# Reading the modulation weights as 64 tiles of 32 contiguous rows in place of 48 tiles of 128 strided rows

**Profiler page.** The page is one execution under the profiler, slowest core; times in us unless marked ns, Lnnn a source line. Parts: engine busy times, 40 slices in busy tenths (PEclk is TensorE's granted clock), DMA queues, the critical chain, the costliest instruction groups (busy, mean ns, idle before and its releaser), DMA issues. The chain is left out here.

```text
span 2169.9 us, 29236 instructions
## 1 busy us (share of the span) xinstructions
PE 1938.5 (89%) x11523; PEld 1480.9 (68%) x11523; DVE 760.4 (35%) x1337; ACT 737.8 (34%) x1028; POOL 1010.5 (47%) x784
## 2 busy tenths in 40 slices
PE   7779878999689897999887898999999997887998
PEld 5557654555367764554476686789988997767997
DVE  3553242111433133111244777821163114533112
ACT  3332321101333221000244545543464434444442
POOL 6326500000346620000274384088888886516886
PEclk9979998999899998999997998999999999998999
DMA  7535668999857668999952253056565654304662
GB/s 265 194 135 179 256 266 338 409 409 409 315 193 267 210 240 351 409 409 409 348 181 99 70 174 97 1 175 183 186 184 168 191 185 160 117 19 127 190 182 93
DMA packets 292613, 477.04 MB, mean 220 GB/s; under 512 B 16426, under 2 KB 196652, under 8 KB 286220
## 3 DMA queue, kind: packets, MB, share of 16 engines
q1 hardware_dynamic: 286508, 459.82, 59.9%
q10 hardware_dynamic: 5984, 15.53, 2.1%
HBM read 474.15 MB, written 1.15 MB: 219 GB/s over the span
## 5 line engine op out<-in xcount | busy, mean ns | idle before, releaser
L642 POOL TENSOR_TENSOR w_lo<-raw,w_hi 128x512 fp32r<-128x512 f32 x780 | 1010.3, 1331 | 1143.0 <-ACT w_hi L1418 1143.0
L709 PE MATMUL PS<-at_hi,w_hi 128*128 128x256 f32 x1680 | 486.8, 290 | 22.7 <-DVE at_lo L1931 18.8
L1418 ACT ACTIVATE w_hi<-raw 128x2048 fp32r<-128x2048 f32 x195 | 371.7, 1908 | 326.8 <-PE PS L711 317.5
L710 PE MATMUL PS<-at_lo,w_hi 128*128 128x256 f32 x1680 | 479.6, 285 | 0.0
L711 PE MATMUL PS<-at_hi,w_lo 128*128 128x256 f32 x1680 | 479.4, 285 | 0.0
L709 PEld LDWEIGHTS PS<-at_hi,w_hi 128*128 128x128 f32 x1680 | 326.9, 195 | 36.4 <-DVE at_lo L1931 16.9
L710 PEld LDWEIGHTS PS<-at_lo,w_hi 128*128 128x128 f32 x1680 | 327.0, 195 | 3.7 <-issue 2.6
L711 PEld LDWEIGHTS PS<-at_hi,w_lo 128*128 128x128 f32 x1680 | 326.7, 194 | 0.0
L709 PE MATMUL PS<-w_hi,at_hi 128*128 128x512 f32 (+1 forms) x480 | 191.6, 399 | 31.9 <-POOL w_lo L642 14.2
L710 PE MATMUL PS<-w_lo,at_hi 128*128 128x512 f32 (+1 forms) x480 | 187.1, 390 | 0.0
L711 PE MATMUL PS<-w_hi,at_lo 128*128 128x512 f32 (+1 forms) x480 | 186.8, 389 | 0.0
(11 more groups left out here) (309 smaller groups left out, 2543.8 us busy)
## 6 DMA issues: line engine op xcount, KB each, us to landing
raw<-ffn_w_gu SPq DMA_DIRECT2D x132, 512.0 KB, 4.9
raw<-ada_w SPq DMA_DIRECT2D x48, 1024.0 KB, 5.6
raw<-ffn_w_down SPq DMA_DIRECT2D x66, 512.0 KB, 4.0
raw<-l_e_up SPq DMA_DIRECT2D x48, 512.0 KB, 14.5
raw<-diff_w_in SPq DMA_DIRECT2D x48, 512.0 KB, 4.6
raw<-l_xkv SPq DMA_DIRECT2D x32, 512.0 KB, 4.8
w_plain_hi<-l_e_gate SPq DMA_DIRECT2D x32, 512.0 KB, 14.9
w_plain_lo<-l_e_gate SPq DMA_DIRECT2D x32, 512.0 KB, 15.2
```

Of the source, the lines that this page charges most:

```text
L642: ins = nc.gpsimd.tensor_tensor(w_lo[:, n % RING, part], raw[:, order_of(n) % RAW, part], w_hi[:, n % RING, part].bitcast(F32), ALU.subtract)
L709: pe.matmul(dst, s_hi, m_hi, start=first, stop=False)
L710: pe.matmul(dst, s_hi, m_lo, start=False, stop=False)
L1418: nc.scalar.activation(w_hi[:, n % RING, :], raw[:, s % RAW, :], ACT.Copy).then_inc(hi_done, 1)
```

**Old kernel.**

- median of 3 runs: 2173.55 us (2171.72 to 2178.8)
- profiled execution, its own time: 2171.72 us
- its span: 2169.9 us, 29236 instructions
- PE busy: 1938.5 us (89%)
- DVE / ACT / POOL busy: 760.4 / 737.8 / 1010.5 us
- mean granted TensorE clock: 0.946
- DMA: 477.04 MB, mean 220 GB/s

**Task.**

```python
D_MODEL = 1024
...
cond_lat = jax.nn.silu(c)
cond_ctx = jax.nn.silu(c_ctx)
for i in range(DEPTH):                       # DEPTH = 2
    mod = (cond_lat @ ada_w[i] + ada_b[i])[:, None, :]
    modc = (cond_ctx @ ada_w[i] + ada_b[i])[None, None, :]
    sh1, sc1, g1, sh2, sc2, g2 = jnp.split(mod, 6, axis=-1)
    csh1, csc1, cg1, csh2, csc2, cg2 = jnp.split(modc, 6, axis=-1)
    ...
```

**Change tried.** A tile of the modulation matrix is now 32 whole rows, one contiguous piece of 768 KB. Each row is cut in four pieces of 1536 columns, and the 128 pieces lie on the 128 partitions. Three matmuls of 512 columns write three column groups. The stationary side, `spread_c`, holds for every tile the 32 condition values, each repeated for its four pieces and masked so that each piece adds to an output row of its own (8 rows: 2 vectors by 4 pieces). It is made by a transpose, a silu, a selecting matmul and one masked multiplication on VectorE. There are 32 tiles for a layer, 64 in all, in place of 24 and 48; the schedule is scaled to that.

```diff
-N_SETUP = 25
+N_SETUP = 23
-MOD_TILES = 24
-MOD_BLOCKS = 3
+MOD_TILES = 32
+MOD_COLS = 1536
-ADA_USED = ([0, 0, 0, 0, 0, 0, 1] + [4, 5, 6, 6] + [10, 11, 11, 12, 12, 12, 12, 13] + [15, 16, 16, 17] + [20, 20, 21, 21]
-            + [26, 26, 27, 27, 28] + [30, 30, 30, 31] + [33, 34, 35, 35, 36, 36, 36, 37] + [39, 39, 40, 40] + [43, 43, 44, 44])
+ADA_USED = ([0, 0, 0, 0, 0, 1, 2] + [6, 7, 8, 9] + [14, 15, 15, 16, 16, 17, 17, 18] + [21, 22, 22, 23] + [27, 27, 28, 28]
+            + [35, 35, 36, 37, 38] + [40, 40, 41, 42] + [45, 46, 47, 47, 48, 48, 49, 50] + [53, 53, 54, 54] + [58, 58, 59, 59])
...
-        cond_in = sb("cond_in", [16, P])
+        cond_in = sb("cond_in", [64, 32])
+        cond = sb("cond", [32, 64])
+        select = sb("select", [P, P + 4])
-        cond = sb("cond", [P, KC, MOD_BLOCKS, 2 * MOD_BLOCKS])
+        spread_c = sb("spread_c", [P, MOD_TILES, 8])
-        mod_parts = [(c, n, slice(32 * n + MOD_BLOCKS * c, 32 * n + MOD_BLOCKS * (c + 1))) for c in range(2) for n in range(4)]
+        mod_parts = [(c, n, slice(32 * n + 4 * c, 32 * n + 4 * c + 4)) for c in range(2) for n in range(3)]
@@ mods_until (SyncE)
-                    b, k = divmod(i, KC)
-                    sp.dma_start(raw[:, s % RAW, :], ada[layer][k * P:(k + 1) * P, b * TILE:(b + 1) * TILE]).then_inc(raw_landed[s % RAW], 16)
+                    rows = ada[layer].rearrange("(i r) (g w) -> i (r g) w", r=32, g=4)
+                    sp.dma_start(raw[:, s % RAW, 0:MOD_COLS], rows[i]).then_inc(raw_landed[s % RAW], 16)
@@ mods (TensorE)
                 if 0 == c.get("ada") < end:
-                    pe.wait_ge(wb_freed, 6)
+                    pe.wait_ge(wb_freed, 7)
...
-                    b, k = divmod(a % MOD_TILES, KC)
-                    for n in range(4):
-                        ins = pe.matmul(mod_bank[32 * n:32 * n + 2 * MOD_BLOCKS, :], cond[:, k, b, :],
+                    for n in range(3):
+                        ins = pe.matmul(mod_bank[32 * n:32 * n + 8, :], spread_c[:, a % MOD_TILES, :],
                                         raw[:, s % RAW, n * 512:(n + 1) * 512], start=a % MOD_TILES == 0, stop=a % MOD_TILES == MOD_TILES - 1)
@@ condition, spread (TensorE; spread is called after the second dense tile pair of layer 0)
-                pe.transpose(bank[:, 0:16], cond_in[:, :], ident[0:16, 0:16]).then_inc(wb_full, 1)
+                pe.transpose(bank[0:32, 0:64], cond_in[:, :], ident[0:64, 0:64]).then_inc(wb_full, 1)
+
+            def spread():
+
+                pe.wait_ge(act_step, 1)
+                bank = wb_wait()
+                pe.matmul(bank[:, 0:64], select[0:32, 0:P], cond[:, :], start=True, stop=True).then_inc(wb_full, 1)
@@ fill (TensorE, inside attention of layer 0); the other calls of mods are scaled in the same way
                         if it < 12:
-                            mods(3 * (6 + (it + 1) // 4) // 4)
+                            mods(6 + (it + 1) // 4)
...
-                    mods(4)
+                    mods(6)
...
-                    mods(10)
+                    mods(14)
@@ ScalarE
-                    for b in range(MOD_BLOCKS):
-                        ins = nc.scalar.activation(cond[:, :, b, b::MOD_BLOCKS], own, ACT.Silu)
-                    ins.then_inc(act_step, 1)
+                    nc.scalar.activation(cond[:, :], bank()[0:32, 0:64], ACT.Silu).then_inc(act_step, 1)
@@ VectorE
+            D1(dve.tensor_copy(select[0:32, 0:P].rearrange("p (r g) -> p r g", g=4),
+                               ident[0:32, 0:32].unsqueeze(2).to_broadcast([32, 32, 4])))
+            D1(dve.tensor_reduce(select[:, P:P + 4], ident[:, :].rearrange("p (r g) -> p g r", g=4), AXX, ALU.add))
...
-                freed(dve.tensor_copy(hs[:, 0, 0:1], hs[:, 0, 0:1]))
+                full()
+                rep_c = bank()[:, 0:64].rearrange("p (c i) -> p i c", c=2).unsqueeze(3).to_broadcast([P, MOD_TILES, 2, 4])
+                own_g = select[:, P:P + 4].unsqueeze(1).unsqueeze(1).to_broadcast([P, MOD_TILES, 2, 4])
+                dve.tensor_tensor(spread_c[:, :, :].rearrange("p i (c g) -> p i c g", c=2), rep_c, own_g, ALU.mult)\
+                    .then_inc(wb_freed, 2)
+                dve.wait_ge(wb_freed, c.get("wb"))
@@ mod_sum (VectorE)
-                for n in range(4):
-                    rows = slice(32 * n, 32 * n + 2 * MOD_BLOCKS)
+                for n in range(3):
+                    rows = slice(32 * n, 32 * n + 8)
```

More of the change, by code:

```diff
@@ L112, in order_of @@
     return n + ADA_BEFORE[min(n, MOE_AT[1])]
-WB_FIRST = 109
+WB_FIRST = 110
 def wb_bank(n):
@@ L362, in build @@
         BAND = V[:, 0:2, :].rearrange("p a (g t) -> p a g t", g=4)
-        mod_parts = [(c, n, slice(32 * n + MOD_BLOCKS * c, 32 * n + MOD_BLOCKS * (c + 1))) for c in range(2) for n in range(4)]
-        mods_grid = mods_d.rearrange("c (l b n w) -> c l n b w", l=2, b=MOD_BLOCKS, n=4)
+        mod_parts = [(c, n, slice(32 * n + 4 * c, 32 * n + 4 * c + 4)) for c in range(2) for n in range(3)]
+        mods_grid = mods_d.rearrange("c (l g n w) -> c l n g w", l=2, g=4, n=3)
         mods_rows = mods_d.rearrange("c (l r p) -> l c r p", l=2, p=P)
@@ L389, in build @@
         gqa_in, gqa_out = A["gqa_w_in_2"][0], A["gqa_w_out_2"][0]
-        loads = [(cond_in[0:8, :], A["c_2"].rearrange("a (k p) -> (a k) p", p=P)),
-                 (cond_in[8:16, :], A["c_ctx_2"].rearrange("(k p) -> k p", p=P)),
+        loads = [(cond_in[0:32, :], A["c_2"].rearrange("a (i r) -> (a i) r", r=32)),
+                 (cond_in[32:64, :], A["c_ctx_2"].rearrange("(i r) -> i r", r=32)),
                  (ident[:, :], A["c_ident"]),
@@ L414, in build @@
             loads.append((gain_in[row:row + 1, :], gain[0:1, :]))
-        bias = A["ada_b_2"].rearrange("l (b n w) -> l n b w", b=MOD_BLOCKS, n=4)
+        bias = A["ada_b_2"].rearrange("l (g n w) -> l n g w", g=4, n=3)
         for _, n, rows in mod_parts:
@@ L566, in modulation_columns @@
                 sp.wait_ge(gs[layer]["used"], MOE_TILES)
-                sp.wait_ge(mod_out, 128 * (layer + 1))
+                sp.wait_ge(mod_out, 96 * (layer + 1))
                 for cnd in range(2):
@@ L628, in _ @@
             sp.wait_ge(out_done, 16)
-            sp.wait_ge(mod_out, 256)
+            sp.wait_ge(mod_out, 192)
         @block.gpsimd
@@ L1018, in cross @@
                     to_at(H, wait=False)
-                    mods(33)
+                    mods(45)
                     at_wait()
@@ L1022, in cross @@
                 gemm(2)
-                mods((15, 39)[layer])
+                mods((20, 52)[layer])
                 to_at(X, wait=False)
-                mods((15, 39)[layer])
+                mods((21, 53)[layer])
                 at_wait()
@@ L1046, in pv @@
                     ins.then_inc(o_full, 1)
-                attention(8, 1, scores, lambda i: 2, pv, lambda it: mods(((23, 54)[layer] + min((it + 1) // 2, 4)) * 3 // 4))
+                attention(8, 1, scores, lambda i: 2, pv, lambda it: mods((23, 54)[layer] + min((it + 1) // 2, 4)))
                 pe.wait_ge(y_freed, c.get("y"))
@@ L1051, in moe @@
             def moe(layer):
-                mods(MOD_TILES * layer + MOD_TILES - 1)
+                mods(MOD_TILES * layer + 31)
                 to_at(X, wait=False)
@@ L1079, in moe @@
                 pe.wait_ge(wb_freed, c.get("wb"))
-                pe.wait_ge(mod_ready, 4 * (layer + 1))
+                pe.wait_ge(mod_ready, 3 * (layer + 1))
                 if layer == 1:
@@ L1266, in _ @@
                     gemm(1)
+                    spread()
                     pe.wait_ge(tab_landed, 16 * 5)
@@ L1270, in _ @@
                     gemm(1, 256)
-                    mods(3)
+                    mods(5)
                     for t in range(NT):
@@ L1315, in _ @@
                     pe.wait_ge(fill_freed, 4)
-                    mods(8)
+                    mods(11)
                     for t in range(NT):
-                        mods(8 + t)
+                        mods(11 + t)
                         transpose_src()
@@ L1327, in _ @@
                         to_cols([H[:, t, 768 + j * P:768 + (j + 1) * P] for j in range(4)])
-                    mods(10)
+                    mods(14)
                     at_wait()
                 else:
-                    mods(25)
+                    mods(34)
                     to_at(X, wait=False)
                     columns(0)
-                    mods(26)
+                    mods(35)
                     head_gains()
                     gemm(1)
-                    mods(27)
+                    mods(36)
                     to_at(HL, wait=False)
@@ L1348, in _ @@
                         ins.then_inc(wb_full, 1)
-                    mods(28)
+                    mods(38)
                     at_wait()
@@ L1361, in _ @@
                     tile_end(ins)
-                    mods(30)
+                    mods(40)
                     at_wait()
@@ L1664, in mod_to_dram @@
             def mod_to_dram(layer):
```

(24 more changed lines are left out.)

**Predicted.** Where the change acts, the prediction took in-order, mostly busy TensorE as the bound, with the queue not full. 20 us more work less 4 and 4 us made 12 us slower: 2185 us, range 2172 to 2198.

**Outcome.** Change in run time: +0.63%.

| | before | after |
|---|---|---|
| median of 4 runs | 2173.49 us (2171.72 to 2178.8) | 2189.78 us (2185.16 to 2195.76) |
| span of the profiled execution | 2169.9 us | 2187.5 us |
| PE busy | 1938.5 us | 1962.1 us |
| mean granted TensorE clock | 0.946 | 0.945 |

The ratio after to before is 1.0063, 95% interval 1.0046 to 1.0082: slower by 13.7 us (0.0063 x 2173.5). The ratio rests on all 23 runs of the change, the table on four; its two medians differ by 16.3 us.

What follows compares the result with a forecast made beforehand.

Steps and rivals of the forecast that it cites:

- ledger: The forecast's sum over the modulation stretches: 20 us added TensorE work, minus 4 and 4 us, giving 12 us slower.
- A tile with three column groups costs the same two passes as one with four: Modulation matmuls on TensorE: column groups run side by side; four take 0.98 us, three should take the same two passes.
- 16 more tiles put 16 to 20 us on the path: Modulation matmuls on TensorE: 16 more tiles add 15.7 us at 0.98 each, or 20 us at the mean 1.26.
- Loads of 768 KB land 0.5 us earlier, which gives 4 us back over eight waits: TensorE's 24.9 us of waits for modulation tiles, in 8 places: smaller transfers land about 0.5 us earlier, saving 4 us.
- Some 4 us are hidden in waits for VectorE: Added TensorE units stand ahead of three waits for VectorE (11.6, 8.9, 7.1 us) and hide some 4 us there.
- The longer start is about neutral: Kernel start: one more matmul and two VectorE steps for the condition vector, fewer small loads; about no net cost.
- Strongest other side: contiguous reading lets the ring run ahead, 2163 us: Modulation loads: most of 24.9 us of waits go, added units vanish in VectorE waits; faster by over 0.3%, chance 0.12.

**Why the forecast's time came true and its reason did not.**

The forecast was 2185 us, slower by 12. Measured was a ratio of 1.0063, slower by 13.7 us. Its ledger was: 16 to 20 us for 16 more groups of two passes on TensorE (the sum took the 20), less 4 us for earlier landings, less 4 us hidden in waits for VectorE. That the two agree within 2 us is luck: the cost did not come from where the ledger put it.

**The main cause is the number of places that the modulation tiles take in the ring of four slots, 64 in place of 48.** Every tile, of modulation or of dense weights, takes one slot in turn. The runs show that the added places cost the time; how they do is shown in part. With bytes and full TensorE groups held at the values of the kernel before, and 16 loads of 4 KB put in as further places, on the change's schedule, the kernel took 2201.82 us, ratio 1.0134. With 48 places nothing that was tried came near: 16 added TensorE groups gave 1.0008, contiguous reads 1.0004, and the change's points at which tiles are due, scaled to 48 and rounded up, 0.9974. With 64 places nothing took the cost away: without the matmuls of 16 tiles 1.0067, with strided reads 1.0070, with the later due points of the kernel before 1.0114. So the 13.7 us are a net figure: the change also moved some tiles earlier, and with points as alike as whole tiles allow, 64 places cost 19 us (1.0063 against 0.9974) or 25 us (1.0114 against the kernel before).

Point by point:

- *A tile with three column groups costs the same two passes as one with four.* Right: 0.97 and 0.98 us.
- *So 16 more tiles put 16 to 20 us on the path.* This step failed. The size of the work was right: the modulation matmuls were busy 17 us longer (77.2, against 60.24), and all of TensorE 14.7 us up to the second router. But with the matmuls of 16 tiles taken out again the time stayed (2189.62 us), and 10.5 us of work became 11.4 us of idle time; with 16 groups added to the kernel before, it rose by 1.7 us (ratio 1.0008, 0.9994 to 1.0022). By these intervals some 5 us of the cost could still be work, not 16. TensorE does this work where it would wait anyway: taken out, it left 6.2 us more of waits for VectorE and 3.0 more for GpSimd's splitting of dense tiles; put in, it took up 5.2 us of waits for modulation tiles and 4.0 for VectorE. The ledger of busy and idle time (14.7 us more busy, 4.0 us less idle) fitted the forecast closely, and was not the cause. The Trainium skill (Perfetto Trace Analysis, Identifying the Most-Contended Engine) says that matmul busy time is a poor measure of how close TensorE is to its limit. No run here tests that; they show that it is no measure of what added work costs either (10.5 us less of it, and the same time).
- *Loads of 768 KB land 0.5 us earlier, which gives 4 us back over eight waits.* This failed too. The landing went from 5.6 to 5.3 us, the waits from 24.9 us in 8 places to 24.6 in 12: next to nothing came back, as there were more of them. With 48 places, loads of 768 KB did bring 4 us (2170.61 us, with a quarter of the bytes left out). The Trainium skill (DMA: Bandwidth & Descriptors, Anatomy of one DMA) splits the time of a transfer that GpSimd issues into some 2.0 us that do not scale and a part that grows with the bytes. These loads are issued by SyncE, and the trace agrees in kind only: loads of 4 KB among loads of 1 MB landed after 1.6 us at the least and 4.0 us in the median, those of 1 MB after 4.7 and 4.9 us. In the median a tiny load takes nearly as long to land as a full one.
- *Some 4 us are hidden in waits for VectorE.* The three waits did shrink, by 4.8 us (27.6 to 22.8). The term is too small: in the change, waits of all kinds hid the work of the 16 added groups almost wholly.
- *The longer start is about neutral.* Right: with the change's start and the later due points, the stretch that ended at 75.4 us before ended at 75.2 us.
- *Strongest other side: contiguous reading lets the ring run ahead, 2163 us.* Wrong in its premise: contiguous or strided made no difference, at 1 MB (ratio 1.0004) or at 768 KB (1.0070, against 1.0063 with contiguous tiles). Its other half, that the added units vanish in waits, is what the runs showed.

How the places cost: a load is issued when the tile four places ahead of it has been used, and issues go in program order. From 690 to about 840 us the issue of modulation tiles waited 53.2 us before (44.7 for GpSimd's splitting of dense tiles, 8.5 for TensorE's use of modulation tiles) and 75.8 us after (57.2 and 18.6). These are rows of the queue's waits, before and then after the change (L445 and L447 issue modulation tiles, L455 and L457 dense tiles, L538 and L540 expert weights):

```profile
SPq L445 <- POOL w_lo L642: 44.7, 6, 19.8
SPq L455 <- POOL w_lo L642: 41.7, 6, 16.4
SPq L538 <- PE PS L677: 13.6, 2, 9.0
SPq L445 <- PE PS L677: 8.5, 1, 8.5
```

```profile
SPq L447 <- POOL w_lo L644: 57.2, 8, 19.8
SPq L457 <- POOL w_lo L644: 40.2, 5, 12.7
SPq L447 <- PE PS L678: 18.6, 3, 10.6
...
SPq L540 <- PE PS L678: 0.7, 1, 0.7
```

The dense loads waited about as long as before, and the expert loads less (0.7 us after, 13.6 and a further 1.8 before): they came later because the modulation tiles ahead of them had waited. So these rows show how the experts lost their lead, 27.3 us before and 16.3 after. They do not show the 10.7 us that had gathered by the router of the second layer (827.9 to 838.6 us), 6.8 of them by the router of the first: the stretch from 691.6 to 838.6 us is as long as its counterpart before (147.0 us). The next 2.8 us came in the experts behind it, where the queue ran at 409 GB/s without the pause of before, and the stage ended 13.5 us later; most of the 2.8 us is longer busy time of TensorE for the same matmuls (268.9 and 271.4 us). The same stage was 2.6 to 3.0 us longer in every profile with 64 places, and at most 0.1 us longer in every one with 48. In the first layer, where the lead stayed at 27 us, the expert stage cost nothing more.

Open: how the 10.7 us divide over single turns is not shown; each wait shifts the next. With 48 loads of 1 MB and 16 of 4 KB in the 64 places, TensorE's waits for modulation tiles were the largest new term (33.7 us in 15 places, 24.9 in 8 before), but in the change itself they did not grow (24.6). Why that kernel (2201.82 us) cost some 13 to 15 us more than 64 loads of 768 KB was not separated either; its TensorE work other than modulation took 6.5 us longer up to the second router (657.8, against 651.4), at a mean granted clock of 0.936 against 0.945.

**What to carry to other kernels.**

Where short-lived and long-lived tiles share a small ring, count the turns as well as the bytes: every tile takes a slot, a landing and a place in the issue order, and here a quarter fewer bytes in each did not pay for a third more of them. Before putting added engine time on the path because busy time grows, test it both ways, work taken out and work put in: idle time that shrinks or grows by the same amount, at the same total time, means that another chain sets the pace. The loads of the next stage stand in the same issue order, so ask how much lead they lose.

**What the runs showed that was not expected.**

- Reading 128 rows of 8 KB at a stride of 24 KB took as long as one contiguous 1 MB (2173.89 against 2174.78 us, ratio within 0.9990 to 1.0018).
- A load of 4 KB behind others of 1 MB landed after 4.0 us in the median, one of 1 MB after 4.9 us (the two lines of loads in the kernel with 16 tiny tiles, 4 KB first):

```profile
DMA to landing us min/median/max: 1.6/4.0/9.0
...
DMA to landing us min/median/max: 4.7/4.9/11.3
```

- 16 loads of 4 KB and 16 tiny matmuls, with no more bytes and no more full matmul groups, went with 27 us (2201.82 against 2174.84 us).
- Moving the due points of the modulation tiles by at most one tile made some 11 us with 64 places (ratio 1.0114 against 1.0063) and made the kernel with 48 places 0.26% faster.
